# Expert products of the first group started on half of its rows' columns, in a one-core decoder step

### What is the reference?

```python
def _hier_moe(xn, w_rg, b_rg, w_re, b_re, w_gate, w_up, w_down):   # xn = RMSNorm(h) * gain
    t = xn.reshape(-1, D_MODEL)                                    # 264 x 1024, float32
    ...                                                            # top-1 of 4 groups, top-2 of its 8 experts
    for g in range(N_GROUPS):                                      # 4 groups x 8 experts, D_EXPERT = 256
        hid = jax.nn.silu(jnp.einsum('nd,edf->nef', t, w_gate[g])) * jnp.einsum('nd,edf->nef', t, w_up[g])
        y = y + jnp.einsum('nef,efd->nd', hid * combine[:, g, :, None], w_down[g])
    return y.reshape(shp)
```

### What does the change do?

The rows `x2_rows` are stored with their 1024 columns in another order: column p * 8 + c lies at c * 128 + p, so that a part c is contiguous and half 0 of a collection holds parts 0 to 3. In the first group, half 0 is collected, copied, transposed and multiplied (`begin`), and only then half 1 collected and transposed. Within the first group's turn the second group is collected after the second products and no longer before them. In every group the transposes and ScalarE's copy of them come in two halves, with a signal each.

```diff
-            def collect(i):
-
-                for half in range(2):
+            def collect(i, halves=(0, 1)):
+
+                for half in halves:
...
-            def turn(i):
-
-                pe.wait_ge(s_xg0, i + 1)
-                pe.wait_ge(s_xg1, i + 1)
-                for c in range(KC):
-                    last = nc.tensor.transpose(PS[:, c // 4, c % 4 * QUAD:(c % 4 + 1) * QUAD],
-                                               xg.rearrange("p h n -> p (h n)")[:, c:D:KC], ident)
-                last.then_inc(s_gtr, 1)
+            def turn(i, halves=(0, 1)):
+
+                for half in halves:
+                    pe.wait_ge(s_xg1 if half else s_xg0, i + 1)
+                    for c in range(4):
+                        last = nc.tensor.transpose(PS[:, half, c * QUAD:(c + 1) * QUAD],
+                                                   xg[:, half, c * P:(c + 1) * P], ident)
+                    last.then_inc(s_gtr, 1)
...
-                pe.wait_ge(s_gT, i + 1)
+                pe.wait_ge(s_gT, i * 2 + 1)
                 pe.wait_ge(s_first[b], use * 128 + 128)
                 gate_up(0, b).then_inc(s_half, 1)
...
                 turn_back(i)
-                collect(i + 1)
+                first = isinstance(i, int) and i == 0
+                pe.wait_ge(s_gT, i * 2 + 2)
+                if not first:
+                    collect(i + 1)
                 pe.wait_ge(s_second, i * 128 + 128)
                 gate_up(1).then_inc(s_gu, 1)
+                if first:
+                    collect(i + 1)
                 turn(i + 1)
...
-            collect(0)
-            turn(0)
+            collect(0, (0,))
+            turn(0, (0,))
             begin(0, 0, 0)
+            collect(0, (1,))
+            turn(0, (1,))
             quad(0, 1, 0)
...
             def turned(i):
-                act.wait_ge(s_gtr, i + 1)
-                nc.scalar.copy(xgT.rearrange("p (b c) n -> p b (c n)", b=2), PS[:, 0:2, :]).then_inc(s_gT, 1)
+                for half in range(2):
+                    act.wait_ge(s_gtr, i * 2 + (half + 1))
+                    nc.scalar.copy(xgT[:, 4 * half:4 * half + 4, :].rearrange("p c n -> p (c n)"), PS[:, half, :]
+                                   ).then_inc(s_gT, 1)
...
                 if ahead:
                     returning(i)
-                    collected(i + 1)
+                    if not first:
+                        collected(i + 1)
                 act.wait_ge(s_gu, i + 1)
                 nc.scalar.activation(act_e, PS[:, 2, 0:DE], ACT.Silu).then_inc(s_act, 1)
+                if first:
+                    collected(i + 1)
                 if ahead:
                     turned(i + 1)
...
-                made = nc.vector.tensor_tensor(x2_rows[t][0:n, cols], x_rows[0:n, t, cols], g2_all[0:n, cols], ALU.mult)
+                by_part = lambda x: x.rearrange("n (p c) -> n c p", c=KC)
+                made = nc.vector.tensor_tensor(
+                    x2_rows[t][0:n, :].rearrange("n (c p) -> n c p", c=KC)[:, :, cols.start // KC:cols.stop // KC],
+                    by_part(x_rows[0:n, t, cols]), by_part(g2_all[0:n, cols]), ALU.mult)
```

### What does the profiler show before the change?

How to read it: one execution, slowest core, us unless ns; L and a number is a source line. 1 busy time by engine, 2 the same in 40 slices (tenths; PEclk the granted TensorE clock), 3 DMA queues, 4 the chain that set the end, 5 groups by cost and what they waited for, 6 DMA issues and landing times.

```text
span 664.4 us, 7517 instructions
## 1 busy us (share of the span) xinstructions
PE 562.7 (85%) x2900; PEld 317.7 (48%) x2900; DVE 371.5 (56%) x679; ACT 136.2 (20%) x267; POOL 129.8 (20%) x116
## 2 busy tenths in 40 slices
PE   3998889989999467988979997797998989788882
PEld 1775567877888424446468445332322323222220
DVE  4069999999999998820423144734342442414124
ACT  3013401115211144451610021110101111010102
POOL 1625441111111877772000000000000000000001
PEclk9999989999999567985999999798999999999997
DMA  8999768798874948999469983469999999999951
GB/s 311 398 357 334 288 235 325 291 402 299 289 281 133 378 153 314 422 423 394 172 163 408 384 340 106 148 220 417 419 420 418 421 420 421 420 420 421 407 233 68
DMA packets 66318, 213.83 MB, mean 322 GB/s; under 512 B 15379, under 2 KB 17955, under 8 KB 58092
## 3 DMA queue, kind: packets, MB, share of 16 engines
q1 hardware_dynamic: 52108, 137.46, 53.2%
q0 software_dynamic: 11392, 73.41, 28.8%
q10 hardware_dynamic: 2784, 2.51, 1.1%
HBM read 208.76 MB, written 4.60 MB: 321 GB/s over the span
## 4 chain that ended last, share of the span: by engine, by line
PE 44%; DVE 24%; SPq 10%; DMA 7%; ACT 6%; issue 5%; POOL 3%; ACTq 1%; DVEq 0%
PE PS L619 7%; SPq L469 7%; DVE arena L1734 6%; PE PS L1185 6%; DVE x_rows L1738 6%; PE PS L1167 5%; PE PS L1080 4%; PE PS L1095 4%; PE PS L1193 3%; DMA arena<-in_w_down 3%; SPq L474 3%; PE PS L1233 3%; DMA arena<-in_w_up 2%; POOL arena L549 2%; POOL temp L549 1%
## 5 line engine op out<-in xcount | busy, mean ns | idle before, releaser
L619 PE MATMUL PS<-xT,arena 128*128 128x264 f32 x608 | 145.6, 399 | 0.8 <-ACT arena L1376 0.5
L619 PEld LDWEIGHTS PS<-xT,arena 128*128 128x128 f32 x608 | 116.8, 195 | 26.4 <-issue 4.7
L1734 DVE TENSOR_TENSOR arena<-arena,x_rows 128x2048 f32<-128x2048 f32 x32 | 73.1, 2283 | 21.2 <-ACT x_rows L1328 21.1
L1738 DVE TENSOR_REDUCE x_rows<-arena 128x32 f32<-128x2048 f32 x32 | 73.2, 2287 | 1.1
L549 POOL DMA_INDIRECT arena<-in_cache_k_b,unit_idx x32 | 44.6, 1395 | 138.9 <-DVE x_rows L1738 134.5
L1193 PE MATMUL PS<-temp 128*128 128x512 f32 (+1 forms) x96 | 48.9, 646 | 12.4 <-DVE temp L2261 8.1
L1185 PE MATMUL PS<-arena,temp 128*32 128x512 f32 x384 | 48.0, 644 | 9.3 <-DMA arena<-in_w_up 4.8
L609 POOL TENSOR_TENSOR small<-small,consts 128x1 f32<-128x1 f32 x3 | 2.6, 868 | 241.2 <-DVE small L2297 241.2
L2237 DVE TENSOR_TENSOR x_rows<-PS,x_rows 128x512 f32<-128x512 f32 (+1 forms) x48 | 32.9, 687 | 24.4 <-PE PS L1193 24.3
L549 POOL DMA_INDIRECT arena<-in_cache_v_b,unit_idx x32 | 34.9, 1090 | 29.6 <-PE PS L1025 13.4
L2261 DVE COPY temp<-PS 128x512 f32<-128x512 f32 x8 | 5.5, 691 | 55.1 <-PE PS L1233 55.1
(11 more groups left out here) (374 smaller groups left out, 804.2 us busy)
## 6 DMA issues: line engine op xcount, KB each, us to landing
arena<-in_w_down SPq DMA_DIRECT2D x32, 1024.0 KB, 15.9
arena<-in_w_gate SPq DMA_DIRECT2D x48, 512.0 KB, 13.1
arena<-in_w_up SPq DMA_DIRECT2D x48, 512.0 KB, 13.6
arena<-in_w_in SPq DMA_DIRECT2D x9, 2048.0 KB, 11.3
temp<-in_w_gate SPq DMA_DIRECT2D x12, 512.0 KB, 14.8
temp<-in_w_up SPq DMA_DIRECT2D x12, 512.0 KB, 14.7
temp<-in_w_out SPq DMA_DIRECT2D x1, 4096.0 KB, 15.3
x_rows<-in_x_prompt SPq DMA_DIRECT2D x2, 1024.0 KB
```

The costliest lines, as they stand in the source:

```text
L619: last = nc.tensor.matmul(PS[0:m, n % 2, 0:T], w[:, k, c0:c0 + m], xT[:, k, :], start=(k == 0), stop=(k == KC - 1))
L1734: nc.vector.tensor_tensor(k_ring[:, u], k_ring[:, u], q_all[:, b % 2:b % 2 + 1, :].to_broadcast([P, 4, H * HD]), ALU.mult).then_inc(s_mul, 1)
L1738: nc.vector.tensor_reduce(z_s[:, b, :].rearrange("p (h r) -> p r h", r=R)[:, 4 * u:4 * u + 4, :], k_ring[:, u].rearrange("p r (h d) -> p r ...
```

### How long did it take before?

| what | value |
| --- | --- |
| median of 3 runs | 668.36 us (667.34 to 669.69) |
| profiled execution: its time, its span | 666.25 us, 664.4 us |
| PE, DVE, ACT busy | 562.7, 371.5, 136.2 us |
| DMA moved from 460 to 615 us | 419 to 421 GB/s in every stretch |
| first group: collection, first and second half | 420.72 to 425.37, 425.30 to 428.33 us |
| its eight transposes; copy of them by ACT | 429.27 to 430.41; 430.45 to 431.46 us |
| its first products; second products | 431.51 to 436.49; 442.88 to 446.52 us |
| second group's collection | 436.95 to 442.94 us |
| second group's first products; first group's w_down products | 448.99 to 452.63; 452.63 to 456.11 us |

### What did the forecast say?

Weight loads were taken to set the end: a first release 4.1 us earlier and a third 1.9 us later cancel, changing the end by about 0, within 1.5. Predicted 668.2 us, 8 in 10 between 665.6 and 670.6.

### Did it help?

New time over old: 1.008, so slower.

The changed kernel took 672.47 us (median of 20 runs, 669.61 to 676.62), the kernel before 667.23 us (20 runs, 661.49 to 674.12): 1.008 times as long, 95% interval 1.0062 to 1.0099. The profiled execution of the changed kernel took 676.62 us, span 674.7 us, the longest of its 20 runs, so its trace shows more of the loss than the median run has.

A forecast was written before the change was run, and what follows sets the result against it.

The forecast's parts named there:

- the loads set the end: From the first group on, weight loads bound the kernel; each buffer release feeds 4.19 MB, about 10 us of transfer.
- The distance from the second release to the third: First group's second products end at 442.6 us; next collection, copies, transposes and products follow, third release at about 458.0 us.
- the third release only 1.9 us late: Third handing back of weight buffers at about 458.0 us instead of 456.1, after work moved behind the first release.
- The forecast of no change: Loads' lead gone after two releases; third set begins near 459.7 us, end changes about 0, within 1.5; same 0.57.
- the 21.9 of the forecast: Second release, at the end of the first group's second products: 442.6 us of the trace instead of 446.5.
- the loss to the lower clock: TensorE's second products 5.0 us for 3.6, strided row products costlier: third release near 460, end about 670.8 us; slower 0.19.
- The lead of 4.1 us: First group's first products end at about 432.4 us, so the first buffer release comes 4.1 us earlier.
- the saved half of the transposes and copies: First products no longer wait for half of the first group's transposes and of their copy: 0.6 + 0.4 us.

### Why was the prediction wrong?

**The main cause.** The change was slower because the first expert group, taken in halves, hands back its third set of weight buffers too late. Each handing back (a release) lets the next set of weights be loaded. In the profile the third release stood 28.3 us behind the first instead of 19.6. The first two sets are together about 20 us of loads, so the loads ran dry, and from the first release to the landing of the last weights it took 215.0 us instead of 205.6. With the first group whole again and the second group's collection back in its old place, the new storage and the split transposes kept, the kernel took 664.74 us, 0.9971 of before, with 19.1 us from the first release to the third and 205.0 us of loading. With the group whole and the second group's collection moved as in the change it took 663.84 us (0.9947). The five traced kernels that take the group in halves spent 25.3 to 32.9 us from the first release to the third and 211.8 to 222.2 us loading; the three with a whole group, the kernel before among them, 19.1 to 19.6 and 205.0 to 205.6.

**What held.** The prediction said that the loads set the end and that the times of the three releases count. In all eight traces the time of loading grows with the distance from the first release to the third, and from the third release to the landing of the last weights it is 185.1 to 189.3 us in each. The distance from the second release to the third was forecast at 15.4 us and measured at 15.39 in the profile of the change. That it fits so closely is in part luck: in the two variants named next it was 17.0 and 17.1.

**The step that failed: the third release only 1.9 us late.** It was set at 458.0 us, 37.3 behind the start of the first collection, and was 41.9 behind it in the profile of the change. It was 39.3 with VectorE's return table (the table that brings a group's results back to their rows) built ahead of its copy, and 39.5 with products that nothing reads put into TensorE's waits. The sum took the durations from the trace before, at the clock that had been granted there. Its terms were mis-sized at these places, in the profile of the change: the first half of the collection took 5.76 us instead of 4.65, four transposes 1.12 instead of 0.6, the first products 5.24 instead of 4.98, the second products 6.00 instead of 3.6, turning the table 0.82 instead of 0.6. They make 4.5 of the 4.6 us, and each ran at a granted clock of 0.50 (1.2 GHz) for most of its time. This trace is the longest of 20 runs, and the slow first collection (1.1 us) stands in it alone. In the two variants the first collection took 4.6 and 4.7 us as forecast, and most of their 2.0 and 2.2 us lies in the second group's first products, 5.1 and 5.2 us instead of 3.6, again at the lower clock. So what failed is the clock at which the sum priced TensorE's stages: it took the lower one for the first products alone (4.98 us). Which further stage ran at it differs from kernel to kernel.

The forecast of no change for a third release near 37.3 us fits the one kernel that had it: with the table built first and the second group's collection ahead, the group still in halves, the third release stood at 37.2 us and the time was 668.05 us, 1.0000 of before (its second release, at 28.1 us, was later than the 21.9 of the forecast). The prediction had named the loss to the lower clock, with a third release 39.3 us behind the start and 670.8 us, but as the less likely side.

**The lead of 4.1 us was credited to the halves.** The first release came 2.3 us earlier in the profile of the change, 3.6 to 4.1 in the other kernels with halves. But with the whole group it comes 3.2 us earlier too, at 12.6 us behind the start instead of 15.8. There the transposes and their copy come in two halves, the first of which runs while the second half of the rows is still being copied, and the products behind them then ran at the full clock (3.64 us instead of 4.98, 1.3 of the 3.2 us). The prediction had counted the saved half of the transposes and copies (1.0 us) as part of what the halves bring, and did not ask what the split gives to a whole group. So the halves buy at most 0.8 us (11.8 instead of 12.6). They pay for it with the second half's collection (about 3.0 us), its copy, its transposes and their waits between the first and second release: 12.9 us between these two in the change instead of 10.0, although the second group's collection of 5.9 us had left that stretch.

**What was suspected and is not the cause alone.** VectorE's wait: building the return table in its idle 12 us took the wait away and left the time at 672.15 us (1.0086). The moved collection: put back ahead of the second products, with the group still in halves, the time rose to 679.67 us (1.019), since the collection then ran at the lower clock behind the wait for the table, 11.4 us instead of 5.9. Only the two edits together brought the kernel back to 1.0000, at 668.05 us; measured beside it, the group taken whole and only the collection moved gave 663.84.

**What stays open.** How the 5 us of the median divide between the lower clock and the longer order. With products that nothing reads in TensorE's waits, the second products took 3.64 us where the change's took 6.00, and the time was 670.37 us (1.0044, interval 1.0011 to 1.0077), which overlaps the change's own interval. All five traces of kernels in halves show the group's first products at 5.2 to 5.3 us, so this part isn't an accident of one run; the 6.00 us of the second products was seen in one.

### What carries over to other kernels?

Where loads set the end and each release of buffers feeds them for a fixed time, count the distance between the first release and the last that the stream needs, not how early the first comes: an earlier start is lost as soon as a later release falls behind it by more than the loads in hand. Splitting a stage on a busy engine pays where its half runs under another engine's copy (the split transposes: a first release 3.2 us earlier, 1.3 of them by the clock), and costs where the engine must wait for each half, because each wait adds to the chain, and here products behind such waits ran at the lower clock. When a sum moves a stage to a place with waits, price it at both levels of the clock.

### What did the runs show of the hardware?

TensorE's products ran at the lower clock behind short waits. With the return table built first and the group in halves, the engine waited 0.73 and 0.68 us around four transposes (0.66 us), and the granted clock, 1.00 from 425 to 426 us, was 0.52 on average from 426 to 429 us; the products there took 5.28 us. With the group whole, where one wait of 0.27 us stood, they took 3.64. In the change the granted clock was 0.50 in every stretch from 414 to 433 us, also while TensorE was busy without a break from 423 to 428; in the trace before it was 1.00 from 424 on, in the same collection, and in the six variants too it rose within the first half of the collection. Why it did not in this run stays open. First the stretch with the table built first, then three of the change:

```profile
426.00:429.00 3.00, 2.81 (x16) 0.79 (x20) 0.40 (x3) 0.14 (x1) 0.00 (x0) 0.52 0.00 0
```

```profile
423.00:428.00 5.00, 5.00 (x6) 1.17 (x4) 3.31 (x14) 0.00 (x0) 0.00 (x0) 0.50 0.11 46
428.00:433.00 5.00, 3.60 (x17) 1.31 (x20) 0.00 (x0) 1.17 (x2) 0.00 (x0) 0.50 0.01 3
441.00:447.00 6.00, 5.15 (x27) 1.52 (x31) 4.57 (x21) 1.57 (x2) 0.00 (x0) 0.50 1.00 326
```

The Trainium skill, in the page "TensorE: Matmul & The Clock Gate", section "What's actually happening", says that "the default state is throttled, and activity releases the throttle"; the stretches at 0.50 behind waits agree with it, but the busy one from 423 to 428, which did not bring the clock back, does not, and there the measurement decides.

VectorE's row products became slower when they read with a stride of 8 elements (32 bytes), to 1.6 times their time: the instruction of 128x512 went from 686 to 1090 ns, that of 128x1024 from 1225 to 2027. The groups of that line, first of the kernel before, then of the change (minimum, median and maximum in ns):

```profile
L2068 DVE TENSOR_TENSOR oaT<-x_rows,temp x2: 681/686/692, 403.6 to 409.7; 128x512 f32<-128x512 f32 x2
```

```profile
L2083 DVE TENSOR_TENSOR oaT<-x_rows,temp x2: 1081/1090/1100, 404.7 to 410.8; 128x512 f32<-128x512 f32 x2
```

The last of these instructions lies on the path ahead of the products that choose the experts and takes 0.4 us longer (1.10 to 1.11 us instead of 0.69) in every kernel that keeps the new storage, the faster two included. The Trainium skill, in the page "SBUF — State Buffer", section "Door 1: The DMA port swizzle (why `[64,N]` ≈ `[32,N]`)", says that an access which crosses into a new line of 16 bytes pays a penalty, so that 4 fp32 elements are the widest free stride; the trace agrees, with 1.6 times at 8 elements; no run here has a stride of 4.
